# Recurrence of an RWKV-7 layer: the next chunk's N products moved into the middle level of the inversion

## What was changed

N gets a second buffer (NT_odd), used by alternate chunks. The N products of c+1 are issued in two halves: z=0 in level 5 between its second P product and its first Q product, z=1 behind level 5's last Q product. The bonus sum moves behind level 6, where the N products were. VectorE makes the reciprocal ahead of level 4's first copy, kk between the two copies of level 4, and B and A behind level 4; C and R follow after N's copy. GpSimd inverts before it clears T. The DMA queue sends N out before it loads the next front. In the first chunk the second half of the decay front moves behind level 4, and ahead of it N is formed one projection output earlier.

```diff
-        FACTORS = 4
+        FACTORS = 2
-        NT, TT = NTx, TTx
+        NT, TT = (NTx, NT_odd), TTx
...
                 def body(c, side, further=True):
+                    relay_out(c + 1, 1 - side)
                     if further:
                         load_front(c + 2)
-                    relay_out(c + 1)
                     relay_back(c + 1)
...
                     if not last:
                         key_part(c + 1, 1 - side)
+                        invert(c + 1)
                         clear(c + 1)
-                        invert(c + 1)
...
                     if first:
-                        for part in (0, 1):
-                            front(part, 1, 1)
+                        front(0, 1, 1)
...
                     parts((4,))
                     if not first:
                         rescale(c - 1)
-                    level(FIRST_LEVEL)
+                    parts((5,))
+                    level(FIRST_LEVEL, 0)
+                    parts(("unit",))
+                    level(FIRST_LEVEL, 1)
+                    if first:
+                        front(1, 1, 1)
+                    parts((8, "BA"))
                     if not first:
                         gated_sum(c - 1, 1 - side)
-                    parts((3, 5))
-                    level(FIRST_LEVEL + 1)
-                    parts((8, 9, 6, 7))
-                    level(NLEV)
+                    parts((3,))
+                    for z in range(2):
+                        level(FIRST_LEVEL + 1, z)
                     if not last:
-                        copy_nt(c + 1)
+                        copy_nt(c + 1, 1 - side)
+                    parts(("C", "R"))
+                    for z in range(2):
+                        level(NLEV, z)
+                    parts((9,))
...
-                for part in (0, 1, 2, 3, 4, 5, 8, 9, 6, 7):
+                for part in (0, 1, 4, 2, 5, "unit", 8, "BA", 3, "C"):
                     front(part, 0, 0)
...
-                def transposed_products(c, side):
-                    pe.wait_ge(factors, FACTORS * c + FACTORS)
-                    for z in range(2):
-                        products("NT", z, B, A, side, nt_done)
+                def transposed_products(c, z, side, bank=NT_BANK):
+                    pe.wait_ge(n_factors, 2 * c + 2)
+                    products(bank, z, B, A, side, nt_done)
...
                         double_p(lv, 1)
+                        if not last_chunk and lv == FIRST_LEVEL + 1:
+                            if not first:
+                                pe.wait_ge(ln_ready, c)
+                            pe.wait_ge(ss_ready, c + 2)
+                            transposed_products(c + 1, 0, 1 - side)
                         double_q(lv, 0)
...
                         double_q(lv, 1)
                         if not last_chunk and lv == FIRST_LEVEL + 1:
-                            if not first:
-                                pe.wait_ge(ln_ready, c)
-                            sum_bonus(c + 1, 1 - side)
+                            pe.wait_ge(nt_out[0], 2 * c + 4)
+                            transposed_products(c + 1, 1, 1 - side)
                     if not last_chunk:
-                        pe.wait_ge(bonus_out, c + 2)
-                        pe.wait_ge(ss_ready, c + 2)
-                        transposed_products(c + 1, 1 - side)
+                        pe.wait_ge(nt_out[1], 2 * c + 4)
+                        sum_bonus(c + 1, 1 - side)
...
                 def first_sums(n):
                     if n == V_AT + 3:
                         sum_kk(0)
-                    if n == V_AT + 4:
-                        sum_bonus(0, 0)
-                    if n == V_AT + 6:
-                        pe.wait_ge(bonus_out, 1)
-                        pe.wait_ge(ss_ready, 1)
-                        transposed_products(0, 0)
+                    if n == V_AT + 5:
+                        pe.wait_ge(ss_ready, 1)
+                        for z in range(2):
+                            transposed_products(0, z, 0, NT_FIRST_BANKS[z])
+                    if n == V_AT + 6:
+                        pe.wait_ge(nt_out[0], 2)
+                        sum_bonus(0, 0)
```

More of the change, by code:

```diff
@@ L1944, in rwkv_mix @@
         behind = 4 * P + 5 * T + 8 * P + 2 * P + 16 * P + 16 * HD + 48 * P + 3 * T + 8 * TC + T - 2 * P
-        over_out = sb("over_out", [P, OUT_END_WORDS - FRONT_WORDS - behind])
+        NT_odd = sb("NT_odd", [P, 4, 4, P])
+        over_out = sb("over_out", [P, OUT_END_WORDS - FRONT_WORDS - behind - 16 * P])
         masks = sb("masks", [P, 2, NLEV - FIRST_LEVEL, P], U32)
@@ L1979, in rwkv_mix @@
         bonus_out = sem("bonus_out")
+        n_factors = sem("n_factors")
         factors = sem("factors")
@@ L2064, in rwkv_mix @@
         BANKS = dict(zip(KINDS, (0, 2, 6, 4, 0, 2)))
-        BANKS["NT", 0], BANKS["NT", 1] = 2, 6
+        NT_FIRST_BANKS, NT_BANK = (2, 6), 2
         TOK_BANKS = (2, 3, 6, 4, 5)
@@ L2126, in load_tail, with relay_out @@
                                  ).then_inc(tail_loaded[side], 16)
-                def relay_out(c):
+                def relay_out(c, side):
                     for z in range(2):
@@ L2132, in relay_out @@
                         for q in range(TILES):
-                            sp.dma_start(scratch_tile("blocks", z, q), tile(NT, z, q)).then_inc(tiles_stored[z], 16)
+                            sp.dma_start(scratch_tile("blocks", z, q), tile(NT[side], z, q)).then_inc(tiles_stored[z], 16)
                     for z, dst in enumerate((packed_in, lower)):
@@ L2157, in between_stores @@
                     first_loads(n)
-                    if n == V_AT + 6:
-                        relay_out(0)
+                    if n == V_AT + 5:
+                        relay_out(0, 0)
                 proj.sync(sp, between_stores)
@@ L2326, in front @@
                         then(nc.vector.reciprocal(norm[:, 0], norm[:, 1]))
+                    elif part == "unit":
                         settled()
@@ L2333, in front @@
                                                             op0=ALU.mult, op1=ALU.mult))
-                    elif part == 6:
+                    elif part == "BA":
                         dve.wait_ge(e_ready, 4 * c + 4)
                         settled()
-                        nc.vector.tensor_tensor(B[:, side], B[:, side], cs[:, :, :], ALU.mult).then_inc(factors, 1)
+                        nc.vector.tensor_tensor(B[:, side], B[:, side], cs[:, :, :], ALU.mult).then_inc(n_factors, 1)
+                        nc.vector.tensor_tensor(A[:, side], dA[:, :, :], twice(kk[:, :]), ALU.mult).then_inc(n_factors, 1)
+                    elif part == "C":
                         nc.vector.tensor_tensor(C[:, side], C[:, side], cs[:, :, :], ALU.mult).then_inc(factors, 1)
                     else:
-                        for dst, d, by in ((A, dA, kk[:, :]), (R, dR, r)):
-                            nc.vector.tensor_tensor(dst[:, side], d[:, :, :], twice(by), ALU.mult).then_inc(factors, 1)
+                        assert part == "R"
+                        nc.vector.tensor_tensor(R[:, side], dR[:, :, :], twice(r), ALU.mult).then_inc(factors, 1)
                         then(nc.vector.tensor_tensor(fac[:, side], emid[:, :, 0:TC - 1], emid[:, :, 1:TC], ALU.mult))
@@ L2396, in parts, with level @@
                                 front(part, c + 1, 1 - side)
-                    def level(lv):
-                        for z in range(2):
[L2400 to L2408, removed]
+                    def level(lv, z):
+                        dve.wait_ge(q_done, PER * c + pair(lv, z))
+                        dve.sem_inc(waited, 1)
+                        if lv < NLEV:
+                            mask = masks[:, z, lv - FIRST_LEVEL:lv - FIRST_LEVEL + 1, :].to_broadcast([P, 8, P])
+                            nc.vector.copy_predicated(changed(groups_of(Tm, z), z, lv), changed(mask, z, lv),
+                                                      compact(bank8(Q_BANK + z), lv)).then_inc(inv_out, 1)
+                        else:
+                            nc.vector.tensor_copy(groups_of(TT, z)[HEADS[z], :, HEADS[1 - z]], bank8(Q_BANK + z)[HEADS[z]]
+                                                  ).then_inc(inv_out, 1)
                     parts((4,))
@@ L2448, in body, with copy_nt @@
                     round_up(NSTEP)
-                def copy_nt(c):
+                def copy_nt(c, side, bank=NT_BANK):
                     for h in range(2):
                         dve.wait_ge(nt_done, 4 * c + 3 + h)
-                        nc.vector.tensor_copy(NT[:, 2 + h], bank4(BANKS["NT", 1] + h)).then_inc(nt_out[1], 1)
-                for part in (0, 1, 2, 3, 4, 5, 8, 9, 6, 7):
+                        nc.vector.tensor_copy(NT[side][:, 2 + h], bank4(bank + h)).then_inc(nt_out[1], 1)
+                for part in (0, 1, 4, 2, 5, "unit", 8, "BA", 3, "C"):
                     front(part, 0, 0)
                 dve.wait_ge(proj.x_stored, 16)
```

(43 more changed lines are left out.)

## The program it belongs to

```python
def step(state, inp):
    r_t, w_t, k_t, v_t, a_t, b_t = inp
    sa = jnp.einsum('bhvk,bhk->bhv', state, a_t)
    state = state * w_t[:, :, None, :] + sa[..., None] * b_t[:, :, None, :] + v_t[..., None] * k_t[:, :, None, :]
    return state, jnp.einsum('bhvk,bhk->bhv', state, r_t)
# kk = k*k_k, divided by its norm per head; a_vec = -kk, b_vec = kk*a; forward and reversed, y summed
# out = (groupnorm(y) + sum over both z of sum(r*kz*r_k)*v) * g
```

## Where the time went without the edit

| | before |
|---|---|
| median of 3 runs | 4318.43 us (4317.84 to 4321.69) |
| the profiled execution: its own time, its span | 4318.03 us, 4316.1 us |
| PE busy | 4176.3 us (97%) |
| DVE, ACT, POOL busy | 2368.6, 1443.5, 452.9 us |
| stretch 2250 to 2610 us (chunks 1 to 6): PE, DVE, ACT, POOL busy | 346.61, 243.09, 154.44, 97.89 us |
| granted clock of PE in that stretch | 0.98 |

### One profiled run, no edit

The page is one execution under the profiler, slowest core; times in us unless marked ns, Lnnn a source line. Parts: engine busy times, 40 slices in busy tenths (PEclk is TensorE's granted clock), DMA queues, the critical chain, the costliest instruction groups (busy, mean ns, idle before and its releaser), DMA issues. The chain is left out here.

```text
span 4316.1 us, 60204 instructions
## 1 busy us (share of the span) xinstructions
PE 4176.3 (97%) x22324; PEld 3395.4 (79%) x22324; DVE 2368.6 (55%) x4017; ACT 1443.5 (33%) x1976; POOL 452.9 (10%) x388
## 2 busy tenths in 40 slices
PE   6989999999999999998989998999999999999999
PEld 2456888888888888885779998788888888888887
DVE  6775884555234555556366674587555423444444
ACT  2252333333222222224434443333333322222222
POOL 0001340000000000001432221334000000000000
PEclk9999999999999999998999999999999999999999
DMA  6401345655656666654522212234566665565554
GB/s 269 142 21 69 100 141 184 207 196 194 214 178 234 222 239 217 238 181 164 180 69 61 63 44 59 91 108 146 183 209 208 208 193 176 182 201 181 201 184 141
DMA packets 320459, 700.98 MB, mean 162 GB/s; under 512 B 80120, under 2 KB 146168, under 8 KB 312352
## 3 DMA queue, kind: packets, MB, share of 16 engines
q1 hardware_dynamic: 318000, 682.14, 46.9%
q0 software_dynamic: 2304, 16.78, 1.1%
HBM read 538.39 MB, written 161.00 MB: 162 GB/s over the span
## 5 line engine op out<-in xcount | busy, mean ns | idle before, releaser
L1426 DVE TENSOR_TENSOR pe_lo<-pe_raw,pe_hi 128x2048 fp32r<-128x2048 f32 x222 | 508.9, 2292 | 1267.1 <-ACT pe_hi L1192 1267.1
L860 PE MATMUL bank<-pe_hh,pe_hi 128*128 128x512 f32 x2304 | 913.5, 397 | 13.4 <-DVE pe_hl L1340 9.3
L862 PE MATMUL bank<-pe_hh,pe_lo 128*128 128x512 f32 x2304 | 899.6, 390 | 0.0
L861 PE MATMUL bank<-pe_hl,pe_hi 128*128 128x512 f32 x2304 | 899.6, 390 | 0.0
L860 PE MATMUL bank<-pe_ah,pe_hi 128*128 128x512 f32 x2048 | 796.7, 389 | 0.0
L861 PE MATMUL bank<-pe_al,pe_hi 128*128 128x512 f32 x2048 | 796.7, 389 | 0.0
L862 PE MATMUL bank<-pe_ah,pe_lo 128*128 128x512 f32 x2048 | 796.7, 389 | 0.0
L1192 ACT ACTIVATE pe_hi<-pe_raw 128x2048 fp32r<-128x2048 f32 x272 | 520.4, 1913 | 580.5 <-PE bank L862 579.9
L860 PEld LDWEIGHTS bank<-pe_hh,pe_hi 128*128 128x128 f32 x2304 | 433.8, 188 | 101.4 <-DVE pe_hl L1340 10.6
L862 PEld LDWEIGHTS bank<-pe_hh,pe_lo 128*128 128x128 f32 x2304 | 433.6, 188 | 91.5
L861 PEld LDWEIGHTS bank<-pe_hl,pe_hi 128*128 128x128 f32 x2304 | 434.2, 188 | 85.7
(11 more groups left out here) (318 smaller groups left out, 4914.3 us busy)
## 6 DMA issues: line engine op xcount, KB each, us to landing
pe_raw<-in_stream SPq DMA_DIRECT2D x272, 1024.0 KB, 5.7
acts<-h SPq DMA_DIRECT2D x128, 512.0 KB, 7.7
gates<-pe_shared SPq DMA_DIRECT2D x32, 2048.0 KB, 7.4
pe_w<-gates SPq DMA_DIRECT2D x32, 2048.0 KB, 10.1
h<-acts SPq DMA_DIRECT2D x128, 512.0 KB, 4.1
ada_ring<-in_ada_w SPq DMA_DIRECT2D x32, 768.0 KB, 6.6
at_ada_ring<-in_ada_w POOLq DMA_DIRECT2D x16, 1024.0 KB, 7.3
rwkv_proj<-rp_out SPq DMA_DIRECT2D x64, 256.0 KB, 2.2
```

The lines of the kernel that those rows point to most:

```text
L860: nc.tensor.matmul(out, left[0], right[0], start=start, stop=False)
L861: nc.tensor.matmul(out, left[0], right[1], start=False, stop=False)
L862: return nc.tensor.matmul(out, left[1], right[0], start=False, stop=stop)
L1426: nc.vector.tensor_tensor(lo[:, side], raw[:, side], hi[:, side].bitcast(F32), ALU.subtract).then_inc(low, 1)
```

## Measured

About level: a run takes 0.28% more time than it did.

The changed kernel takes 4332.58 us, median of 7 runs (4330.0 to 4337.93), beside 4319.86 us for the kernel before in the same rounds: ratio 1.0028, 95% interval 1.0019 to 1.0037, that is 8 to 16 us slower. The profiled execution took 4332.58 us with a span of 4330.8 us, 14.7 us more than the one before.

A forecast was written before the change was run, and what follows sets the result against it. In the recurrence, about 490 of 4316 us, TensorE's own sequence sets the pace. Removed waits -6.8, first chunk -4 and the reciprocal +5.4, with moved work cancelling, sum to about -5.4 us: 4313 us, range 4304 to 4321.

The forecast's parts named there:

- the term for the first chunk, -4 us: First chunk and what precedes it: earlier inverse and shorter idle, partly given back by a stall; net about -4 us.
- The stall in level 5: First chunk's middle level: decay exponentials stand before the factors N for the second chunk needs; TensorE stalls some 4 us.
- The opening: Ahead of the first chunk: most of TensorE's 2.79 us idle goes, and the inverse starts about 6 us earlier.
- The removed waits: Six middle chunks: N goes out some 8 us earlier, so TensorE's 6.8 us wait for the inverse goes whole.
- The reciprocal: Ahead of the first level's first copy: 3.35 us of work adds +0.9 us a chunk, six times, +5.4 us.
- The moved work: Per chunk, N products replace the bonus sum in the middle, +1.0 us; the reverse at the end, -0.9 us; cancels.
- The other side that I named: Every chunk's middle level: VectorE's factors late, TensorE stalls 2 us or more, about 4328 us; slower by over 0.2%: 0.11.

The follow-up runs named there:

- two variants with the same stall: The kernel before, second half of the first chunk's decay front behind level 4: 4328.97 us; the changed kernel, first chunk's N one projection output later: 4332.75 us.

## Afterwards

### Why the prediction was wrong: the first chunk

I forecast 4313 us, 5.4 us faster, within 4304 to 4321. Measured were 4332.6, ratio 1.0028 (interval 1.0019 to 1.0037). The main cause that the runs show is one line of the change: in the first chunk the second half of the next chunk's decay front (four VectorE operations) was moved behind level 4, the first of the three levels of the inversion. ScalarE needs it for three exponentials that stand in its order ahead of its copies for level 5. ScalarE stood 4.89 us for it, TensorE then 3.22 us for ScalarE's copies, and behind that stall the granted clock fell. With that line alone put back ahead of level 4, the first chunk (from its level 4 to the second chunk's start) fell from 58.74 to 53.73 us and the median from 4332.6 to 4327.1; put alone into the kernel before, it made that chunk 11.1 us and the time 9.2 us longer (ratio 1.0019, interval 1.0009 to 1.003).

It is half of the loss. The recurrence and what leads into it became 10.1 us longer between the two profiles: 5.0 by this line, 1.8 by a later start of the first chunk's level 4, 1.5 that the first chunk keeps with the line put back, and 1.75 in the six middle chunks, which is no more than such chunks differ between executions.

**The step that failed is the term for the first chunk, -4 us.** It came out at +8.4 us, from the opening (the last projection outputs ahead of the first chunk) to the second chunk's start, and failed in three places.

- *The stall in level 5.* I did foresee that the exponentials would stand in the way, and put 4 us on it, but on the wrong wait: the products that form N for the second chunk, waiting for their factors. What waited was the inversion itself. ScalarE's copies for level 5 are queued behind the exponentials, so TensorE's transposes stopped, and this happens just the same when no N product stands in that level: put into the kernel before, the line brought the same stall of 3.22 us. With the clock behind it, it cost 5.0 us in the changed kernel, so the size was near and the wait was not.
- *The clock.* I put nothing on it. During the 3.22 us TensorE ran nothing, and behind it the granted clock was 0.50, the 1.2 GHz level, for 3.4 us of the changed kernel (0.66 over 5 us), and for 17 and some 20 us in two variants with the same stall. An estimate from these rows, the stall plus half of the slow stretch, gives 4.9, 11.8 and 13.5 us; measured were 5.0, 11.1 and 12.0 beside the same kernel without the stall (for the third, beside the changed kernel with the line put back). The Trainium skill, page "TensorE: Matmul & The Clock Gate", section "Part 1: The HAM clock gate", says that "the default state is throttled, and activity releases the throttle", and calls the number of slow matmuls at a kernel's start run-variable. The traces agree that the slow stretch varies, here behind a stall; with one profile of each kernel, whether the kernel or the execution sets its length is not shown.
- *The opening.* I had the inverse start about 6 us earlier, and level 4 with it. N was asked for one projection output earlier, but its factor A was not there: TensorE stood 6.03 us (2.79 before). Behind that wait the granted clock was 0.50, so the products took 3.79 us instead of 2.06, and the projections ended 5.6 us later. GpSimd began 2.0 us earlier, not 6. The late end also moved the load of the next front (1.5 MB) onto the return of the inverse, which then took 6.68 us from store to load instead of 2.66. Level 4 began 1.8 us later than before. With the first chunk's N products, their copy and their relay one projection output later and the bonus sum behind them, N was made at the same time and at a granted clock of 1.00, in 2.06 us; the return took 2.67 us and level 4 began 5.6 us earlier. So the factor A and not TensorE's place sets when N can begin, and the early place only costs.

**The removed waits: right.** In the six middle chunks TensorE's wait for the inverse (6.8 us in all) is gone whole; their part from the chunk's start to the norm's sum (a product in level 4) fell from 77.74 to 70.89 us, by 6.9.

**The reciprocal: right.** I put +0.9 us a chunk on the 3.35 us reciprocal ahead of level 4's first copy. From the transposes of y to level 5's start it is 2.99 us in a plain middle chunk (one at full clock, the seventh) and was 2.18, +0.8; with the reciprocal of the steady chunks replaced by an operation of 0.42 us, 0.6 a chunk came back.

**The moved work: mis-sized.** I let the N products in the middle level (+1.0) and the bonus sum at the end (-0.9) cancel. In a plain middle chunk the end gave 0.9 back as forecast, but level 5 grew by 1.6: two halves of 1.16 us instead of the bonus sum's 1.08, and longer Q products (the level's second ones) between them. So the six middle chunks came to -6.9 + 8.6, that is +1.75 us, where I had -6.8 + 5.4.

**The other side that I named** was a stall in the middle level of every chunk, and 4328 us. In the middle chunks it does not happen: their waits hold none of the N products for a factor, and in a plain one B and A are done 0.7 us before their products begin. Only the first chunk stalled, and on other grounds. That 4328 lies near the measured time is luck.

What stays open: with the first chunk's front and the opening both as before, the steady part alone measured 6.4 us over the kernel before (interval 3 to 12), by the medians about as much as the decay front's line, and the traces show 3.0 of it, of which the six middle chunks' 2.4 are within what unchanged ones differ. Where the rest lies, and whether it is real, no run shows. Of the 14.7 us between the two profiled executions 6.1 lie ahead of anything that the change touches.

### What to carry to other kernels

When work is moved between two stages, follow it through every engine's own order: what an in-order engine has queued behind a moved operand waits too, and here that was the copies which the busiest engine needed next. A first pass through a loop has another schedule than the steady one and is to be costed by itself. Take a stall of TensorE as possibly more than its length: behind 3.22 us the clock here ran at half speed for as long again, or for 17 to 20 us. Time two executions of the unchanged part before reading a difference of a microsecond or two in it.

### What the runs showed of the hardware

- One stall of 3.22 us, the same in three kernels, was followed by a granted clock of 0.50 (1.2 GHz) for 3.4, 17 and 20 us, in the last two with TensorE busy for 16.23 and 19.93 us of it.
- A wait of 6.03 us ahead of the N products was followed by a granted clock of 0.50 while they ran (3.79 us); behind a wait of 2.79 us in the kernel before it was 1.00 (2.06 us).
- In the opening VectorE's 128x1024 product for A took 3.36 us, against 1.22 in a steady chunk. GpSimd worked on its weights beside it, as the changed kernel's timeline has it:

```profile
2165.87 3.14 POOL L1735 TENSOR_TENSOR rp_wl<-rp_wt,rp_wh 128x1024 fp32r<-128x1024 f32 x1 [1.47 <-ACT rp_wh L1824]
2166.73 3.36 DVE L2342 TENSOR_TENSOR rm_A<-rm_dA,rm_kk 128x1024 f32<-128x1024 f32 x1
```

The Trainium skill, page "GPSIMD Engine Reference", section "1. Specifications", says that GpSimd shares its SBUF interfaces with VectorE, with contention for VectorE instructions that have two SBUF inputs. This pair of rows agrees: the product reads two tiles, and ends 1.1 us after GpSimd's instruction, about its own length without company. No run took GpSimd's work away, so that it is the cause is not shown.
